# Attention stage of a two-layer encoder step: probabilities turned by plain transposes, division moved behind the weighing, output product in four pieces

### What does this kernel compute?

```python
s = (einsum('bqhd,bkhd->bhqk', qn, k_nope) + einsum('bqhd,bkd->bhqk', qp, k_pe)) * MLA_SCALE
mask = k_chunk[None, :] <= (qpos // CHUNK)[:, None]
p = softmax(where(mask, s, -inf), axis=-1)
attn = einsum('bhqk,bkhd->bqhd', p, val)            # 8 heads of 64
y = concatenate([attn, gated], axis=-1) @ w_out     # 1024 x 1024
x = layernorm(ALPHA * x + y, g, b)
```

### What was edited?

Only the attention stage changes (and line numbers behind it move). Six things are done:

1. `turn` uses plain transposes against the identity; it waits for the exponential instead of `diag`. `diag`, the reciprocal of each item and GpSimd's work are gone.
2. `weigh` goes head by head: `pT` (128 columns) is loaded as weights and `val` (64 columns) is streamed. The result stands upright in bank 5, tokens on partitions.
3. Behind the last head of a tile VectorE takes one reciprocal of eight sums and multiplies bank 5 by it into a new tile `att` (`normalise`). TensorE turns `att` by four more transposes per tile; ScalarE copies them.
4. The output product is cut in four pieces of 4 matmuls, behind heads 3, 4, 5 and 6 of the next tile. The transposes of `u` and `att` stand behind heads 1 and 2.
5. The LayerNorm is VectorE's alone: a root by three Newton steps on 128x1 operands in place of ScalarE's root. It runs two tiles behind: residual at head 7, statistics at head 1, centring and finish at head 2 of the tile after. It works in place in `x_tok`.
6. The sample tile's product writes bank 2 and has its own `catS`; `wo` is loaded ahead of the gain and bias.

```diff
+def inverse_root(V, link, y, h, t, mean_square):
+    link(V.tensor_scalar(h, mean_square, EPS, -0.5, ALU.add, ALU.mult))
+    link(V.tensor_scalar(y.bitcast(I32), h.bitcast(I32), -0.5, ROOT_SEED, ALU.mult, ALU.add))
+    for _ in range(3):
+        link(V.tensor_tensor(t, y, y, ALU.mult))
+        link(V.tensor_tensor(t, t, h, ALU.mult))
+        link(V.scalar_tensor_tensor(y, t, 1.5, y, ALU.add, ALU.mult))
...
+            sp.dma_start(wo[:], D["w_out_odd"][0].rearrange("(k p) n -> p k n", p=P)).then_inc(wo_in, 16)
             sp.dma_start(ln.g[:], D["ln_mix_g"][1:2, :].to_broadcast([P, DM])).then_inc(ln_in, 16)
             sp.dma_start(ln.b[:], D["ln_mix_b"][1:2, :].to_broadcast([P, DM])).then_inc(ln_in, 16)
-            sp.dma_start(wo[:], D["w_out_odd"][0].rearrange("(k p) n -> p k n", p=P)).then_inc(wo_in, 16)
...
 def turn(i):
-    pe.wait_ge(g_diag, i + 1)
+    pe.wait_ge(a_p, i + 1)
     if i >= 2:
         pe.wait_ge(d_pT, i - 1)
     for b, (_, at, rows) in enumerate(KB[t]):
-        mm = T.matmul(bank[3 + i % 2][0:rows, b * P:b * P + n], pr[0:n, i % 3, b * P:b * P + rows], diag[0:n, i % 3, 0:n], ...)
+        mm = T.transpose(bank[3 + i % 2][0:rows, b * P:b * P + n], pr[0:n, i % 3, b * P:b * P + rows], ident[0:n, 0:n])

+def weigh(i):
+    pe.wait_ge(d_pT, i + 1)
+    if h == 0 and t >= 1:
+        pe.wait_ge(d_att, t)
     for b, (slot, _, rows) in enumerate(KB[t]):
-        for e in range(2):
-            mm = T.matmul(bank[5][MV * e:MV * (e + 1), h // 2 * P:h // 2 * P + n], val[0:rows, slot, (h + e) * MV:(h + e + 1) * MV],
-                          pT[0:rows, (2 * pair + e) % 4, b, 0:n], ...)
+        mm = T.matmul(bank[5][0:n, h * MV:(h + 1) * MV], pT[0:rows, i % 4, b, 0:n], val[0:rows, slot, h * MV:(h + 1) * MV], ...)
...
     scores(i + 2)
     turn(i)
+    if i >= 1:
+        weigh(i - 1)
+    if t >= 1:
+        p = t - 1
+        if h == 1: ...; turn_u(p, 6)
+        elif h == 2: turn_att(p, 7)
+        elif h == 3: ...; products(p, 0, range(4, 8))
+        elif h == 4: ...; products(p, 1, range(4, 8))
+        elif h == 5: products(p, 0, range(0, 4))
+        elif h == 6: products(p, 1, range(0, 4)).then_inc(p_y, 1)
...
+def normalise(t):
+    dve.wait_ge(a_p, MH * (t + 1))
+    link(V.reciprocal(den[0:n, t % 2, :], den[0:n, t % 2, :]))
+    dve.wait_ge(p_o, MH * (t + 1))
+    V.tensor_tensor(att[0:n, :, :], bank[5][0:n, :]..., den[0:n, t % 2, :].unsqueeze(2).to_broadcast([n, MH, MV]), ALU.mult).then_inc(d_att, 1)
...
     for i in range(N_ITEMS):
         maximum(i + 2)
         turned(i)
+        if h == 0 and t >= 1: normalise(t - 1)
+        if h == 7 and t >= 1: output(t - 1)
+        if h == 1 and t >= 2: ln.statistics(dve, t - 2, ...)
+        if h == 2 and t >= 2: normed(t - 2)
+normalise(NT - 1)
+ln.statistics(dve, NT - 2, ...)
+normed(NT - 2)
+output(NT - 1)
+ln.statistics(dve, NT - 1, ...)
+normed(NT - 1)
```

More of the change, by code:

```diff
@@ L1131, in turn @@
                     for b, (_, at, rows) in enumerate(KB[t]):
-                        mm = T.matmul(bank[3 + i % 2][0:rows, b * P:b * P + n], pr[0:n, i % 3, b * P:b * P + rows], diag[0:n, i % 3, 0:n],
-                                      start=(b == 0), stop=(b == len(KB[t]) - 1), skip_group_check=True)
+                        mm = T.transpose(bank[3 + i % 2][0:rows, b * P:b * P + n], pr[0:n, i % 3, b * P:b * P + rows], ident[0:n, 0:n])
                     mm.then_inc(p_pT, 1)
-                def weigh(pair):
-                    t, h = items[2 * pair]
+                def weigh(i):
+                    t, h = items[i]
@@ L1148, in weigh, with turn_u @@
                     mm.then_inc(p_o, 1)
-                def gated(t):
+                def turn_u(t, into):
                     n = ROWS[t]
[L1153 to L1156, removed]
                     for k in range(4):
[L1158 to L1167, removed]
+                        mm = T.transpose(bank[into][:, k * P:k * P + n], u[0:n, t, k * P:(k + 1) * P], ident[0:n, 0:n])
+                    mm.then_inc(p_u, 1)
+                def turn_att(t, into):
+                    n = ROWS[t]
+                    pe.wait_ge(d_att, t + 1)
+                    for k in range(4):
+                        mm = T.transpose(bank[into][:, k * P:k * P + n], att[0:n, 2 * k:2 * k + 2, :].rearrange("p h d -> p (h d)"), ident[0:n, 0:n])
+                    mm.then_inc(p_att, 1)
@@ new lines, in products, with sample_products @@
+                def products(t, h, rows):
+                    n = ROWS[t]
+                    for k in rows:
+                        mm = T.matmul(bank[6 + h][0:n, :], catP[:, k, 0:n], wo[:, k, h * HALF:(h + 1) * HALF], start=(k == 4), stop=(k == 3))
+                    return mm
+                def sample_products(rows):
+                    for k in rows:
+                        for q in range(4):
+                            mm = T.matmul(bank[2][DEC * q:DEC * (q + 1), 0:256], catS[:, k, :], wo[:, k, q * 256:(q + 1) * 256], start=(k == 4), stop=(k == 3))
+                    return mm
@@ L1169, in _ @@
                 scores(0)
                 scores(1)
-                for i in range(N_ITEMS):
+                for i, (t, h) in enumerate(items):
                     if i + 2 < N_ITEMS:
                         scores(i + 2)
-                    if i >= 2 and i % 2 == 0:
-                        weigh(i // 2 - 1)
                     turn(i)
-                    if tile_before(i, OUT_AT) is not None:
-                        gated(tile_before(i, OUT_AT))
-                        heads(tile_before(i, OUT_AT))
@@ L1184, in _ @@
+                LAST = NT - 1
+                pe.wait_ge(a_p, N_ITEMS)
+                turn_u(LAST, 0)
+                weigh(N_ITEMS - 1)
+                pe.wait_ge(a_u, NT)
+                sample_products(range(4, 8))
+                turn_att(LAST, 1)
+                pe.wait_ge(a_att, NT)
+                sample_products(range(0, 4)).then_inc(p_y, 1)
             @block.scalar
@@ L1247, in turned @@
                     if i >= 4:
-                        dve.wait_ge(p_o, i // 2 - 1)
+                        dve.wait_ge(p_o, i - 3)
                     if t < 4:
```

148 lines of the change are left out of this document (83 added, 65 removed).

### What did one profiled run look like?

One profiled execution on the slowest core, in us unless ns is written; L12 is line 12 of the kernel. 1 busy time (PEld: TensorE's weight loads), 2 busy tenths in 40 slices (PEclk: granted clock), 3 DMA queues, 4 the chain that ended last, 5 costly groups with the idle time before them and its releaser, 6 DMA issues. The chain is left out here.

```text
span 1352.5 us, 12916 instructions
## 1 busy us (share of the span) xinstructions
PE 1025.7 (76%) x4236; PEld 501.2 (37%) x4236; DVE 439.5 (32%) x1169; ACT 319.3 (24%) x657; POOL 295.4 (22%) x355
## 2 busy tenths in 40 slices
PE   5999998754499988772599888888755999977730
PEld 3444443433233333220355444445332433322310
DVE  0034243334332222225423333344343222222228
ACT  2222133231022221113223431122121222211122
POOL 0001011020123333313701111111001332332207
PEclk9999999857599999986699978897876999999975
DMA  9400001307499999966500035000084999999743
GB/s 345 173 0 1 0 0 73 119 34 287 157 372 410 409 411 410 406 242 236 185 2 6 4 113 232 16 16 16 16 306 164 385 410 410 411 412 384 298 165 149
DMA packets 81943, 276.84 MB, mean 205 GB/s; under 512 B 17370, under 2 KB 21515, under 8 KB 72352
## 3 DMA queue, kind: packets, MB, share of 16 engines
q1 hardware_dynamic: 67424, 253.11, 47.8%
q0 software_dynamic: 10624, 17.93, 3.6%
q10 hardware_dynamic: 3840, 5.07, 1.2%
HBM read 268.10 MB, written 24.72 MB: 216 GB/s over the span
## 5 line engine op out<-in xcount | busy, mean ns | idle before, releaser
L1658 PE MATMUL bank<-l_more,l_e_xT 128*64 128x512 f32 x736 | 173.8, 613 | 30.5 <-DMA l_more<-in_expert_w 30.5
L1614 POOL DMA_INDIRECT y_rows<-l_e_y,l_e_scur x66 | 67.2, 1018 | 319.7 <-DVE l_e_y L1757 294.5
L1751 DVE COPY l_e_hidT<-bank 128x128 f32<-128x128 f32 x66 | 19.2, 291 | 291.0 <-PE bank L1667 291.0
L627 PE MATMUL bank<-shared,m_xT 128*128 128x512 f32 x256 | 112.7, 595 | 0.0
L1677 PE MATMUL bank<-l_more,l_e_hidT 128*64 128x512 f32 x368 | 93.3, 626 | 23.7 <-issue 19.5
L1658 PEld LDWEIGHTS bank<-l_more,l_e_xT 128*64 128x64 f32 x736 | 59.3, 140 | 138.9 <-issue 116.4
L1720 ACT ACTIVATE l_e_up<-bank 64x512 f32<-64x512 f32 x66 | 39.2, 593 | 299.7 <-PE bank L1658 299.7
L999 PE MATMUL bank<-shared 128*128 128x512 f32 (+1 forms) x192 | 80.8, 576 | 1.2 <-PEq L131 1.2
L1658 PE MATMUL bank<-shared,l_e_xT 128*64 128x512 f32 x320 | 76.1, 619 | 6.4 <-DMA shared<-in_expert_w 6.4
L1601 POOL DMA_INDIRECT l_e_xg<-x_rows,l_e_gcur x66 | 69.1, 1047 | 52.5 <-POOL l_e_gcur L1598 52.5
L1647 PE MATMUL bank<-ident,l_e_xg 128*128 128x128 f32 x264 | 50.4, 315 | 27.4 <-DMA l_e_xg<-x_rows,l_e_gcur 27.0
(11 more groups left out here) (326 smaller groups left out, 1363.0 us busy)
## 6 DMA issues: line engine op xcount, KB each, us to landing
l_more<-in_expert_w SPq DMA_DIRECT2D x138, 1024.0 KB, 19.5
shared<-in_expert_w SPq DMA_DIRECT2D x60, 1024.0 KB, 18.5
shared<-in_w_in_even SPq DMA_DIRECT2D x4, 2048.0 KB, 20.3
c_y<-y_rows SPq DMA_DIRECT2D x8, 1024.0 KB, 9.2
m_wo<-in_w_out_even SPq DMA_DIRECT2D x1, 4096.0 KB, 25.9
x_rows<-x_tok SPq DMA_DIRECT2D x8, 512.0 KB, 3.3
shared<-in_w_in_odd SPq DMA_DIRECT2D x2, 2048.0 KB, 15.8
m1a_wo<-in_w_out_odd SPq DMA_DIRECT2D x1, 4096.0 KB, 15.3
```

The lines of the kernel that those rows point to most:

```text
L627: mm = T.matmul(bank[c % 2][0:n, :], xT[:, k, t * P:t * P + n], w[c][:, k, :], start=(k == 0), stop=(k == KT - 1))
L1614: nc.gpsimd.indirect_dma_start(out=S.y_rows, out_offset=bass.IndirectOffsetOnAxis(ap=scur[:, j:j + 1].bitcast(U32), axis=0), in_=ysb[:, j, ...
L1658: mm = nc.tensor.matmul(bank[2 + j][SLOTS * h:SLOTS * (h + 1), :], xTs[:, j, q, SLOTS * h:SLOTS * (h + 1)], W.w13(at)[:, :, h, q, :], star ...
```

### How fast was the old version?

| | |
|---|---|
| Median of 3 runs | 1353.87 us (1350.31 to 1356.23) |
| The profiled execution's own time | 1354.31 us |
| Its span | 1352.5 us |
| Granted TensorE clock over the span | 0.882 of full |
| Busy over the span: PE, PEld, DVE, ACT, POOL | 76%, 37%, 32%, 24%, 22% |

### Faster or slower?

New time over old: 0.9736, so faster.

The changed kernel takes 1317.01 us (median of 4 runs, 1314.3 to 1319.95) against 1353.12 (4 runs, 1350.31 to 1356.23): a ratio of 0.9736, with a 95% interval of 0.9712 to 0.9760. That is 36 us less; 1322 was forecast, 31.8 less. The profiled execution took 1319.95 us with a span of 1318.2.

The account below looks back on a forecast made before the run. The attention stage was taken as bound by heads waiting through a chain over all engines. Segments summed to 147.0 against 185.1 us, gain 38.1; less 6.3 for the clock, 31.8 off 1354.3 gave 1322, range 1309 to 1337.

Parts of the forecast that it names:

- Tile 0 and start: Stage start to first product piece: first turn at 2.1 us, eight heads 9.0 instead of 16.1; together 16.6 instead of 25.4.
- Segment a: From the attention stage's first turn to its first output product: 14.5 us forecast, 22.4 before.
- Weigh: Weigh in each head: 0.11 us per instruction because the 128-column load decides, not 0.053 by the 64 streamed columns.
- The three middle segments: From one tile's first product piece to the next tile's: 30.8, 34.2 and 31.2 us instead of 37.5, 39.8 and 39.7.
- The tail: End of the stage after the last piece: VectorE alone for 16.9 us, then 1.4 to the next stage.
- I charge 2.1 us at three stretches, 6.3: Between one tile's last piece and the next's first, TensorE pauses lower the clock: 2.1 us each, 6.3 in all.
- The last segment: From the fourth product's first piece to the next stage: 34.2 us instead of 42.7.
- A: Rival: the clock stays up between tiles, so the 6.3 us charge falls away: 1316 us; chance 0.15.
- C: Rival: transposes starve the clock at four stretches and the pieces behind, 20 us instead of 6.3: 1336; chance 0.10.
- B: Rival: heads wait for VectorE, its small linked instructions costing 0.30 instead of 0.18 us: 1331 us; chance 0.17.
- D: Rival: slower, the clock staying low throughout the stage, with most pieces at 0.50: 1400 us; chance 0.04.
- E: Rival: no gain, the path lying outside the attention stage or next-stage transfers coming into it; chance 0.02.

Follow-up runs that it names:

- e3_matmul_turn: Changed kernel with turn as a float32 matmul against the identity in place of the transpose: 1322.29 us, ratio 0.9785 to the kernel before.
- e7_combined: Changed kernel with ScalarE's root, LayerNorm steps beside the product's pieces, and tile 3's LayerNorm in the tail shared by three engines: 1307.68 us.
- e9_filler: e7_combined plus two float32 matmuls of 512 columns, result unread, behind the transposes of u in the sample tile: 1307.73 us.

### Why was the prediction right, and where not?

**The bound.** Right: the stage went from 185.1 to about 148.5 us (800.6 to 949.15), 36.6 shorter, and the span by 34.3. Of the difference 0.6 is a later start of the stage; the other 1.7 went in the next stages. About 0.8 are waits for transfers (0.3 for a bias of the router, 0.5 for the first gathered rows). The other 0.9 are in the first products of the experts, which took 8.96 instead of 8.04 us: the clock rose in the window that begins 2.5 us after their start, and before in the one that begins 1.1 us after it.

**Tile 0 and start.** 8.15 us for heads 0 to 7 (9.0 forecast). The first four took 4.17 us at the lower clock and the other four 3.98, so the clock, which rose within the tile, is a small part of it. The loop was priced at 2.15 us for two heads and took 2.08, and eight heads at that price are 8.6, not the 9.0 of the sum. Segment a came out at 14.0 for 14.5.

**Weigh.** The price was right, its reason is not shown. In TensorE's timeline of the changed kernel, six such instructions of tile 2 take 0.61 us to the next start; in the sample tile four with the same 64 streamed columns, but only 32 loaded, take 0.45:

```profile
868.93 0.78 PE L1177 MATMUL bank<-m_val,m1a_pT 128*128 128x64 f32 x6
869.54 1.08 PE L1156 MATMUL bank<-m_kT,m_qT 128*128 128x512 f32 x2
...
906.77 0.52 PE L1177 MATMUL bank<-m_val,m1a_pT 128*32 128x64 f32 x4
907.22 0.66 PE L1191 MATMUL bank<-ident,m1a_att 128*128 128x128 f32 x4
```

That is 0.10 us each with 128 loaded columns and 0.11 with 32, both at the upper clock. So the 64 streamed columns at 0.053 did not decide, but "so the load decides" does not hold either, since a quarter of the load came no cheaper. What does set the 0.1 us stays open. The table of the Trainium skill (TensorE: Matmul & The Clock Gate, Back-to-back issue gap) gives some 60 cycles for up to 64 streamed columns, 0.025 us at 2.4 GHz; this trace has four times that for float32.

**Products, stretches and tail.** The three middle segments lie within 1 us of the sum without its charge for the clock. The tail from the end of the last piece (930.87) to the next stage took 18.3, as worked out.

**The term that was mis-sized** is "I charge 2.1 us at three stretches, 6.3". The clock fell in two stretches, not three, and cost some 3 us, all in tile 4; in tile 2 it fell while VectorE was the bound. I had taken a fall for a loss without asking who was waiting; the earlier trace rows already had it: behind falls in three stretches only the fourth product was longer. Set against the table, the forecast with its charge is 151.2 us for the five segments and 146.5 were measured. The charge is 6.3 too much, the start 0.5 and the three middle segments 2.2. The last segment is 4.3 longer than its 34.2: 3.0 for the fall, and the rest in tile 4's heads (one takes 1.0 us of TensorE rather than 0.7) and pieces (3.6 us to the next start for 3.45). So the number came out close partly by luck: a fall that cost 3.0 and dearer heads and pieces took back most of what was charged too much. The stage gained 36.6 us for 31.8; 34.4 of them show between the profiled executions (1354.31 and 1319.95), and the 36.1 between the medians is 1.7 more, within the scatter of the runs (1314.3 to 1319.95 for the changed kernel alone).

**The range.** Its ends are not added up from what is named for them: A less the 3 of weigh gives 1313, not 1309, and C as priced gives 1336, so 1337 takes in all of C and not its middle.

**The rivals.** A was nearest (1316), though not by its mechanism, since the clock did fall. B: the small instructions stood 0.195 apart and not 0.30. D: 15 of 16 pieces began at the upper clock. E: 34.3 of 36.6 us came out at the end. C fell with e3_matmul_turn, and its ground was a misreading besides: the earlier trace rows stop one microsecond short. The next window of the kernel before, and the same place in the changed kernel, where TensorE also runs nothing but the forty transposes:

```profile
991.00:992.00 1.00, 1.00 (x12) 0.83 (x10) 0.00 (x0) 0.83 (x3) 0.00 (x0) 0.97 0.80 308
...
954.00:955.00 1.00, 1.00 (x11) 1.00 (x9) 0.00 (x0) 0.85 (x3) 0.00 (x0) 0.93 0.24 24
```

The clock rose among transposes alone, 5.9 us after the first in the one and 5.0 in the other. The rule that they don't raise it (the Trainium skill, TensorE: Matmul & The Clock Gate, Part 4: PE-mode transpose) does not hold for these float32 transposes; "the trace agrees" was wrong. And where transposes are a fifth of TensorE's busy time, e3_matmul_turn shows no loss by them.

**Where the gain comes from.** Alone in the kernel before, the short chain, with turn's second instruction gone too, takes 29.8 us off the stage, the pieces 14.1, and the Newton root adds 8.2: together 35.7, and the whole change takes 35.6. The closeness is partly chance: the chain alone left the division out, the pieces alone moved the residual and the LayerNorm too, and in the changed kernel the pieces are worth 8.8 and the root costs 6.1. But the order of the three is plain, and the root is a loss in either kernel, which the prediction did not see: it counted the table loads as gone and the small instructions as a price, without asking if the loads had been on the path.

### What carries over to other kernels?

When a stage waits in short hops over many engines, take out the hop whose result can be applied later to a whole tile, and cut long work on the busiest engine so that the others' chains run beside its pieces. Then put what is left on the queue that sets the pace (here the LayerNorm on VectorE) beside those pieces, and leave to an idle engine what it can do while that queue is busy, even if it needs a table load. Before charging a wait or a low clock, ask who is waiting for that engine at that moment.

### What did the runs show of the hardware that was not expected?

A fall of the clock came with TensorE busy 1.00 by the records (901 to 903 in e7_combined, with transposes and narrow matmuls), and it did not come in the one execution with two matmuls of 512 columns among them (e9_filler). The clock rose with TensorE running transposes alone (0.50 until 954 and 0.93 from 954 to 955 in the changed kernel). A float32 instruction that streams 64 columns takes 0.10 to 0.11 us at the upper clock, with 128 loaded columns as with 32. And an instruction on one number per row costs VectorE 0.195 us in a linked chain, so eleven of them cost as much as three copies of 128x512 out of PSUM.
